# New load latencies in the latency model that orders the work of a hybrid decoder layer

### What is the reference?

```python
D_MODEL = 2048
BATCH = 4
SEQ = 2048
DEC_BATCH = 128
DEC_SEQ = 8
...
def hybrid_layer(x, gdn_conv, gdn_S, ssm_conv, ssm_h, p):
    B, L, _ = x.shape
    h = rmsnorm(x, p['attn_norm_w'])
    proj = h @ p['w_in'].astype(jnp.float32)
    offs = np.cumsum(SPLITS)[:-1].tolist()
    qkv_raw, z_g, b_raw, a_raw, z_s, xbc_raw, dt_raw = jnp.split(proj, offs, axis=-1)
    qkv, gdn_conv_new = causal_conv(qkv_raw, gdn_conv, p['gdn_conv_w'], None)
...
    o, gdn_S_new = gated_delta_chunked(q, k, v, g, beta, gdn_S.astype(jnp.float32))
    o = rmsnorm(o, p['gdn_norm_w']) * jax.nn.silu(z_g.reshape(B, L, GDN_HEADS, GDN_DV))
...
    xbc, ssm_conv_new = causal_conv(xbc_raw, ssm_conv, p['ssm_conv_w'], p['ssm_conv_b'])
...
    y, ssm_h_new = ssd_chunked(xs, dt, A, Bh, Ch, ssm_h.astype(jnp.float32))
...
    mix = jnp.concatenate([o, y], axis=-1)
    x = x + mix @ p['w_out'].astype(jnp.float32)
    h2 = rmsnorm(x, p['ffn_norm_w'])
    ff = jax.nn.silu(h2 @ p['w_gate'].astype(jnp.float32)) * (h2 @ p['w_up'].astype(jnp.float32))
    x = x + ff @ p['w_down'].astype(jnp.float32)
    return x, (gdn_conv_new, gdn_S_new, ssm_conv_new, ssm_h_new)
...
    y_prompt, st_p = trunk(x_prompt, z_gconv, z_gS, z_sconv, z_sh, p, final_norm_w)
    y_sample, st_s = trunk(x_sample, state_gdn_conv, state_gdn, state_ssm_conv, state_ssm, p, final_norm_w)
```

### What was edited?

Only numbers in the plan are changed. The lag from the issue of a weight block to its use goes from 9 us to 18, 27 and 17 us for the first three blocks; the later ones keep 9. For the states of the samples, the lag between issue and transfer goes from 1 to 2 us and the transfer on the model's `dma` engine from 5 to 7 us. The lag after `sin` goes from 5 or 6 to 8 or 9 us, that after `ssl` from 4.5 or 5 to 9.3 us. The stores keep their numbers, and no step is added or taken away.

```diff
--- before.py
+++ after.py
@@ -243,7 +243,7 @@
             if u == 0:
                 r = -500.0 + c
             for q in range(4):
-                w = [(L, ('w', k), 9.0)] if c == 0 and q == 0 else []
+                w = [(L, ('w', k), (18.0, 27.0, 17.0)[k] if k < 3 else 9.0)] if c == 0 and q == 0 else []
                 if q:
                     w.append((P, ('fm', u, j, c, q - 1)))
                 elif c:
@@ -698,18 +698,18 @@
         if h >= 3:
             w.append(('dma', ('sts', h - 3), 1.0))
         p.add(S, ('stl', h), 0.9, r, w)
-        p.add('dma', ('stl', h), 5.0, r, [(S, ('stl', h), 1.0)])
+        p.add('dma', ('stl', h), 7.0, r, [(S, ('stl', h), 2.0)])
     for g in (0, 1):
-        p.add(P, ('skt', g), 0.45, r, [(S, ('sin',), 5.0), (A, ('gend',))], 'R', (A, ('skt', g)))
+        p.add(P, ('skt', g), 0.45, r, [(S, ('sin',), 8.0), (A, ('gend',))], 'R', (A, ('skt', g)))
         p.add(A, ('sktq', g), 2.0, r, [(P, ('skt', g))])
         p.add(A, ('skt', g), 0.6, r, [(A, ('sktq', g))])
     p.add(A, ('slnk',), 0.6, r, [(A, ('sktq', 0)), (A, ('sktq', 1))], table='exp')
     p.add(V, ('slnk',), 0.6, r, [(A, ('slnk',)), (V, ('gend',))])
     p.add(A, ('skd',), 0.25, r, [(V, ('slnk',))], table='exp')
     for g in (0, 1):
-        p.add(V, ('sdte', g), 1.15, r, [(V, ('slnk',)), (S, ('sin',), 6.0)])
+        p.add(V, ('sdte', g), 1.15, r, [(V, ('slnk',)), (S, ('sin',), 9.0)])
         p.add(A, ('sdt', g), 1.25, r, [(V, ('sdte', g))], table='exp')
-        p.add(P, ('sgram', g), 0.9, r, [(S, ('sin',), 5.0), (V, ('sdte', g))], 'R', (V, ('snt', g)))
+        p.add(P, ('sgram', g), 0.9, r, [(S, ('sin',), 8.0), (V, ('sdte', g))], 'R', (V, ('snt', g)))
         p.add(V, ('snt', g), 0.7, r, [(P, ('sgram', g)), (A, ('sdt', g))])
     p.add(S, ('snto',), 0.6, r, [(V, ('snt', 0)), (V, ('snt', 1))])
     p.add(S, ('sub',), 0.6, r, [(S, ('snto',), 3.5), (P, ('y', 12, 15))])
@@ -721,9 +721,9 @@
     p.add(S, ('spo',), 0.6, r, [(V, ('sbase16', 3))])
     p.add(S, ('spb',), 0.4, r, [(S, ('spo',), 3.5)])
     for g in (0, 1):
-        p.add(P, ('svt', g), 0.45, r, [(S, ('sin',), 5.0), (A, ('slnk',))], 'R', (A, ('svt', g)))
+        p.add(P, ('svt', g), 0.45, r, [(S, ('sin',), 8.0), (A, ('slnk',))], 'R', (A, ('svt', g)))
         p.add(A, ('svt', g), 1.5, r, [(P, ('svt', g))])
-        p.add(P, ('sqt', g), 0.45, r, [(S, ('sin',), 5.0), (A, ('gend',))], 'R', (A, ('sqtq', g)))
+        p.add(P, ('sqt', g), 0.45, r, [(S, ('sin',), 8.0), (A, ('gend',))], 'R', (A, ('sqtq', g)))
         p.add(A, ('sqtq', g), 2.0, r, [(P, ('sqt', g))])
         p.add(P, ('sqk', g), 0.9, r, [(V, ('snt', g)), (P, ('sqt', g)), (A, ('sdt', g))], 'R', (V, ('sqk', g)))
         p.add(V, ('sqk', g), 1.3, r, [(P, ('sqk', g))])
@@ -763,7 +763,7 @@
             p.add(A, ('sf2', g), 0.3, r, [(V, ('sf1', g))], table='exp')
             p.add(V, ('sf3', g), 0.2, r, [(A, ('sf2', g))])
             p.add(A, ('sf4', g), 0.3, r, [(V, ('sf3', g))], table='exp')
-            w = [(A, ('sf4', g)), (S, ('sin',), 6.0)] + ([(P, ('str', 0))] if g else [(P, ('y', 12, 15))])
+            w = [(A, ('sf4', g)), (S, ('sin',), 9.0)] + ([(P, ('str', 0))] if g else [(P, ('y', 12, 15))])
             p.add(V, ('sf5', g), 1.15, r, w)
             p.add(P, ('str', g), 0.45, r, [(V, ('sf5', g))] + ([(S, ('smix', 0), 2.0)] if g else []), 'R', (A, ('str', g)))
             p.add(A, ('str', g), 0.6, r, [(P, ('str', g))])
@@ -793,24 +793,24 @@
         elif b >= 3:
             w.append(('dma', ('hns', b - 3), 1.0))
         p.add(S, ('hnl', b), 0.7, r, w)
-        p.add('dma', ('hnl', b), 5.0, r, [(S, ('hnl', b), 1.0)])
+        p.add('dma', ('hnl', b), 7.0, r, [(S, ('hnl', b), 2.0)])
     p.add(P, ('sbt',), 0.25, r, [(S, ('sbcl',), 3.5)], 'R', (A, ('sbt',)))
     p.add(A, ('sbt',), 0.4, r, [(P, ('sbt',))])
     p.add(P, ('scb',), 0.45, r, [(S, ('sbcl',), 3.5)], 'R', (V, ('scb',)))
     p.add(V, ('scb',), 0.4, r, [(P, ('scb',))])
     for g in (0, 1):
-        p.add(P, ('sxt', g), 0.45, r, [(S, ('ssl',), 4.5)], 'R', (V, ('sxt', g)))
+        p.add(P, ('sxt', g), 0.45, r, [(S, ('ssl',), 9.3)], 'R', (V, ('sxt', g)))
         p.add(A, ('sxs', g), 0.6, r, [(P, ('sxt', g))])
         p.add(V, ('sxt', g), 0.7, r, [(A, ('sxs', g))])
-    p.add(L, ('sae',), 2.5, r, [(S, ('ssl',), 4.5)])
+    p.add(L, ('sae',), 2.5, r, [(S, ('ssl',), 9.3)])
     p.add(P, ('alp',), 1.9, r, [(L, ('sae',))], 'R', (A, ('alp',)))
     p.add(A, ('alp',), 0.3, r, [(P, ('alp',))], table='exp')
     for q in range(4):
-        p.add(V, ('sme', q), 1.4, r + 2, [(S, ('ssl',), 5.0)])
+        p.add(V, ('sme', q), 1.4, r + 2, [(S, ('ssl',), 9.3)])
         p.add(A, ('smx', q), 0.62, r + 2, [(V, ('sme', q))], table='exp')
     for g in (0, 1):
         p.add(V, ('smd', g), 1.3, r + 2, [(A, ('smx', 2 * g + 1)), (A, ('smx', 2 * g)), (V, ('scb',))])
-        p.add(L, ('bz', g), 3.6, r, [(A, ('sbt',)), (S, ('ssl',), 4.5)] + ([(P, ('shu', 3, 3))] if g else []))
+        p.add(L, ('bz', g), 3.6, r, [(A, ('sbt',)), (S, ('ssl',), 9.3)] + ([(P, ('shu', 3, 3))] if g else []))
     for b in range(8):
         g = b // 4
         for s4 in range(4):
@@ -819,7 +819,7 @@
             if k >= 2:
                 w.append((P, ('syo', (k - 2) // 4, (k - 2) % 4)))
             elif k == 1:
-                w.append((S, ('ssl',), 4.5))
+                w.append((S, ('ssl',), 9.3))
             p.add(P, ('sht', b, s4), 0.45, r, w, 'R', (A, ('sht', b, s4)))
             p.add(A, ('sht', b, s4), 0.6, r, [(P, ('sht', b, s4))])
             w = [(A, ('sht', b, s4))]
```

### What did one profiled run look like?

One profiled execution on the slowest core, in us unless ns is written; L12 is line 12 of the kernel. 1 busy time (PEld: TensorE's weight loads), 2 busy tenths in 40 slices (PEclk: granted clock), 3 DMA queues, 4 the chain that ended last, 5 costly groups with the idle time before them and its releaser, 6 DMA issues.

```text
span 2847.2 us, 56898 instructions; the slowest of 8 cores (2826.7 to 2847.2 us)
## 1 busy us (share of the span) xinstructions
PE 2602.2 (91%) x18963; PEld 1736.2 (61%) x18963; DVE 1483.9 (52%) x3262; ACT 918.0 (32%) x2487; POOL 330.0 (12%) x278
## 2 busy tenths in 40 slices
PE   5789989999989999999679799999999999999997
PEld 4567767778767777777657545544544454445543
DVE  5666776776666667668555323344224422443145
ACT  5835454565545464445321201100000000000004
POOL 3000001001001001101122100101110111101102
PEclk9989999999989999999778789999999999999999
DMA  9544144254342455545557874756754676357643
GB/s 219 136 79 73 51 69 71 62 74 75 66 73 53 65 64 61 57 61 59 132 157 204 200 151 94 101 57 75 89 61 43 74 89 71 38 71 89 75 45 133
DMA packets 517414, 250.41 MB, mean 88 GB/s; under 512 B 364649, under 2 KB 488453, under 8 KB 513418
## 3 DMA queue, kind: packets, MB, share of 16 engines
q0 software_dynamic: 307152, 105.00, 33.9%
q1 hardware_dynamic: 209838, 140.73, 19.6%
q10 hardware_dynamic: 144, 1.05, 0.1%
HBM read 302.02 MB, written 49.71 MB: 124 GB/s over the span
## 4 chain that ended last, share of the span: by engine, by line
PE 80%; DVE 7%; DMA 4%; issue 4%; ACT 3%; SPq 1%; DVEq 0%; POOL 0%; ACTq 0%; POOLq 0%
PE pb L1351 13%; PE pb L1792 12%; PE pb L1788 12%; PE pb L1801 12%; PE pb L1767 4%; PE pb L1303 4%; PE pb L1385 4%; PE pb L1287 3%; PE pb L1293 3%; DVE tmb L2342 2%; PE pb L1624 1%; PE pb L1710 1%; DMA w<-w_in 1%; PE pb L1518 1%; PE pb L1656 1%
## 5 line engine op out<-in xcount | busy, mean ns | idle before, releaser
L1351 PE MATMUL pb<-hT,w 128*128 128x348 bf16 (+1 forms) x2976 | 517.1, 319 | 41.4 <-DVE K L2345 22.1
L1351 PEld LDWEIGHTS pb<-hT,w 128*128 128x128 bf16 x2976 | 290.8, 100 | 182.0 <-issue 48.9
L2342 DVE TENSOR_TENSOR fft<-sil,pb 128x512 bf16<-128x512 f32 x132 | 73.2, 554 | 605.9 <-PE pb L1792 605.9
L1788 PE MATMUL pb<-h2t,wg 128*128 128x512 bf16 (+1 forms) x2112 | 364.7, 326 | 0.0
L1792 PE MATMUL pb<-h2t,wu 128*128 128x512 bf16 (+1 forms) x2112 | 364.7, 326 | 0.0
L2316 ACT ACTIVATE sil<-pb 128x512 f32<-128x512 f32 x132 | 64.8, 491 | 928.9 <-PE pb L1788 928.9
L1801 PE MATMUL pb<-wd,fft 128*128 128x512 bf16 x1584 | 344.0, 379 | 0.7 <-DVE x L2342 0.7
L2342 DVE TENSOR_TENSOR x<-x,pb 128x512 f32<-128x512 f32 x396 | 269.7, 687 | 70.1 <-PE pb L1801 69.6
L1788 PEld LDWEIGHTS pb<-h2t,wg 128*128 128x128 bf16 x2112 | 179.4, 98 | 168.3
L1792 PEld LDWEIGHTS pb<-h2t,wu 128*128 128x128 bf16 x2112 | 178.9, 98 | 166.2
L1801 PEld LDWEIGHTS pb<-wd,fft 128*128 128x128 bf16 x1584 | 154.5, 98 | 185.3 <-issue 1.6
(11 more groups left out here) (391 smaller groups left out, 3853.0 us busy)
## 6 DMA issues: line engine op xcount, KB each, us to landing
w<-w_in POOLq DMA_DIRECT2D x52, 512.0 KB, 7.5
wg<-w_gate POOLq DMA_DIRECT2D x44, 512.0 KB, 7.2
wu<-w_up POOLq DMA_DIRECT2D x44, 512.0 KB, 9.6
wd<-w_down POOLq DMA_DIRECT2D x11, 2048.0 KB, 21.0
xs<-xin SPq DMA_DIRECT2D x17, 1024.0 KB, 7.6
xs<-xin SPq DMA_DIRECT2D x36, 256.0 KB, 2.8
y<-yb SPq DMA_DIRECT2D x9, 1024.0 KB, 4.2
gbc<-GRd SPq DMA_DIRECT2D x32, 256.0 KB, 3.8
```

Of the source, the lines that this page charges most:

```text
L1351: ins = pe.matmul(b[:, 0:n + 4], W3[:, kc, :], hT3[:, kc, t0:t0 + n + 4], start=(kc == 0), stop=(kc == 15))
L1788: ins = pe.matmul(b[:, 0:n], wg[:, kc, :], H2T3[:, kc, t0:t0 + n], start=(kc == 0), stop=(kc == 15))
L2342: done(dve.tensor_tensor(out, a, b, op), *what)
```

### How long did it take before?

| | |
|---|---|
| time, median of 3 | 2846.41 us (2843.71 to 2853.11) |
| profiled execution: time, span of the slowest core | 2848.82 us, 2847.2 us |
| spans of the 8 cores | 2826.7 to 2847.2 us |
| TensorE busy | 2602.2 us (91%) |
| VectorE, ScalarE, GpSimd busy | 1483.9, 918.0, 330.0 us |
| granted TensorE clock, slowest core | 0.945 of full speed |
| HBM read, written | 302.02 MB, 49.71 MB |

### Did it help?

New time over old: 0.9934, so faster.

The kernel after takes 2829.86 us against 2846.29 us before (medians). The ratio is 0.9934, with a 95% interval of 0.9909 to 0.9959: 18.8 us less, between 11.7 and 25.9. The ratio compares fast runs alone; two of the eight runs of the kernel after were slow ones (3195.71 and 3237.29 us) and lift its median. The profiled execution of the kernel after took 2827.38 us, with spans of 2799.2 to 2825.8 us on the 8 cores, and TensorE is busy 2587.6 us (92%) of the longest.

The account below looks back on a forecast made before the run. The planned part, to about 1640 us, was taken as bound by TensorE and its order of waits. Gains of 2 + 6 + 2 = 10 us minus some 3 us gave 7 us less, 2839 us, range 2818 to 2864.

Parts of the forecast that it names:

- faster as the likeliest outcome: Whole kernel: chance 0.45 of faster by over 0.3%, 0.30 of within 0.3%, 0.25 of slower by over 0.3%.
- a shorter wait for the first weight block: Start, before the first projection: TensorE stood 5.3 us; later first projections in its list were to win 2 us of it.
- the waits for their inputs: Samples: TensorE waited 8.1 us for ssl and 3.5 us for sin; longer lags were to win 6 of 11.6 us.
- that for the states: Samples: TensorE waited 17.7 us for one state block; the new numbers explain little of it, so 2 us won.
- steps pushed back: Samples: steps now pushed behind where they need not be were to cost some 3 us.
- the reordering of all 14 units: Strongest slower case: another pass kept, all lists change, one more wait like the 17.7 us gives 2864 us; slower chance 0.25.

### Why was the prediction right, and by which step it was not?

The kernel got faster: 2829.9 us against 2846.3, ratio 0.9934 (0.9909 to 0.9959). The forecast was 2839 us with a range of 2818 to 2864, faster as the likeliest outcome. The direction and the range held. The forecast gain of 7 us was under half of the measured 18.8, and the place of most of the gain was missed.

**The main cause.** Most of the gain comes from another order of the prompt units (the stretch from the first unit's last projection block, at about 120 us, to the last unit's, at about 1335 us), not from the loads whose lags were changed. With the changed kernel's order only up to that last projection block, and the old numbers behind it, the kernel took 15.4 us less than before (ratio 0.9946, 0.9927 to 0.9965). With the old order up to that block and the new one only behind it, it took 4.0 us less (0.9986, 0.9972 to 0.9999). The product of the two, 0.9932, is the whole change. With the new numbers of the samples but the old lags of the weight blocks it took 21.1 us less (0.9926, 0.9902 to 0.9950), so the new lags of the first weight blocks are not what won it. Idle TensorE in the prompt units fell from 107.4 to 97.3 us (median of the cores) in the changed kernel and to 95.0 us with its prompt order alone; between two kernels with the same prompt order it differed by 2.4 us.

**Why numbers of the samples reorder the prompts.** The search takes its priorities from a backward pass that starts at the model's end, and keeps the best of its turns. New numbers at the end change every turn's priorities from there back to the start. For a better prompt order the new numbers were neither enough nor needed. With all of them but another turn kept, idle TensorE in the prompt units was 107.9 us, as before. With all of the old numbers and 40 turns instead of 12, it was 86.7 us, and the kernel took 32.2 us less (0.9887, 0.9868 to 0.9905). So the order before left much to win, and the change replaced it by a better draw.

**Not every new draw wins.** With nothing but the lag of every weight block lowered from 9 to 8.5 us, another order was kept and the time did not change (1.0007, 0.9988 to 1.0026). In the table, "only the tail" has the new order behind the last projection block alone, "only the prompt order" has it ahead of that block alone, "another turn" has all new numbers with the eleventh turn kept, "40 turns" has the old numbers and a longer search, and "samples alone" has the new numbers without the new weight lags. The model, laid out under the new numbers, compares with the chip as follows. Each column is a difference from the kernel before in us: the last projection block and TensorE's last planned step in the model, then the last projection block and the start of the output projection on the chip (profiled execution, median of the cores), then the time by the ratio.

| kernel | model, last block | model, last step | chip, last block | chip, output projection | time |
|---|---|---|---|---|---|
| the change | -10.1 | -12.2 | -14.6 | -21.5 | -18.8 |
| only the tail | 0.0 | -1.4 | +3.9 | -1.9 | -4.0 |
| only the prompt order | -10.1 | -10.0 | -16.0 | -8.0 | -15.4 |
| weight lag 8.5 us | -11.1 | -11.8 | -5.6 | -4.9 | +2.0 |
| another turn | +6.8 | +4.8 | -1.8 | -6.1 | -6.0 |
| 40 turns | -18.3 | -18.5 | -31.9 | -32.2 | -32.2 |
| samples alone | -14.2 | -16.1 | -24.8 | -25.3 | -21.1 |

Apart from the 8.5 us lag, the model ranks the three kernels of the largest gains as the chip does (the change and the samples alone have intervals that overlap), and it is off by up to 14 us for a single kernel. The kernel with the old prompt order and the new tail has the very lists of before up to the last projection block, and its +3.9 us there is how far two profiled executions differ by themselves.

**The start.** The forecast counted 2 us from a shorter wait for the first weight block. That wait fell from 5.3 to 1.4 us on the slowest core, but no gain shows: idle TensorE up to the first unit's last block was 46.1 us before and 45.3 after, where two kernels with the same start differed by 2.5 us, and a new wait of 5.5 us for ScalarE stands in front of the same projection line. The forecast took the shorter wait for time won, and another wait filled it. Without the new lags for these blocks the kernel was as fast as with them (0.9926 against 0.9934, with intervals that overlap).

**The samples.** The forecast counted 6 us from the waits for their inputs, 2 us from that for the states, and took off 3 us for steps pushed back: 5 us. With only the part behind the last projection block planned anew the kernel took 4.0 us less (0.3 to 8.0), with 3.5 us less idle TensorE there. The mechanism held, and so did the net size; the terms did not, as they were all too small and cancelled. On core 0 the 9.2 us wait for `sg`, the last input of the state-space samples, is gone, and that for a state went from 17.5 to 12.9 us:

```profile
PE pb L1287 <- DMA hn<-st_s: 17.5, 1, 17.5
PE pb L1573 <- ACT jnk L1818: 15.8, 1, 15.8
PE pb L1287 <- DMA sg<-GRSd: 9.2, 1, 9.2
...
PE pb L1656 <- POOL sxz L3066: 3.2, 2, 2.0
```

```profile
PE pb L1573 <- ACT em L2129: 16.5, 1, 16.5
PE pb L1287 <- DMA hn<-st_s: 12.9, 2, 11.8
PE pb L1656 <- POOL sxz L3066: 10.1, 4, 4.0
...
PE pb L1287 <- DMA skq<-SCVd: 2.5, 1, 2.5
```

(core 0 before, then after, behind the last projection block.) Of the 13.8 us that these two waits lost, the waits for `sxz` took 6.9 us and that for `skq` 2.5 us back: 9.4 us, where the forecast had 3. The steps that go first instead have waits of their own. For the states the forecast counted 2 us; on core 0 that wait was 15.3 to 23.8 us in the four kernels with the old numbers behind the last projection block and 8.9 to 12.9 us in the four with the new ones. From that block to the output projection the four with the old numbers take 306 to 310 us and the four with the new ones 298 to 302 us (medians of the cores). So the samples' share may be nearer to the upper end of its interval than to 4.0 us; it is smaller than that of the prompt order all the same.

**The step that failed.** The forecast took all that could be won for idle time in front of loads with too short a lag, and added up 10 - 3 = 7 us from it. It named the reordering of all 14 units, but only as the way in which the kernel could get slower, "with nothing won". It is the same event that won 15.4 of the 18.8 us. That the time still fell inside the range is owed to the range, not to the sum. A search that keeps the best of 13 orders can fall either way when its numbers change, and the old order's 107.4 us of idle TensorE in the prompt units was room to gain as much as to lose. The forecast should have put a term of either sign on it, about as large as the spread between turns (20 us in the model, from the sixth turn of the new plan on).

In the traces the engines run their lists in order, so that one early wait holds all that is behind it. TensorE's wait for `sg` is there in all four kernels with the old numbers behind the last projection block (9.2, 7.4, 7.6 and 5.7 us on core 0) and absent in all four with the new ones, whatever prompt order came ahead. The Trainium skill, "PSUM — Partial Sum Buffer", section "Engine vs sequencer instructions", states that the queues of ScalarE, VectorE and GpSimd are strictly first in, first out, and that matmuls start and complete in program order. For TensorE these traces agree; the order of the other three queues was not looked at.

What stays open: which pairs of steps make one prompt order better than another on the chip, why the model gives the order of the 8.5 us lag 11.8 us that the chip does not, and what part of the gain goes through the granted clock. And the plans with old and new numbers were not drawn often enough to say whether new numbers give better prompt orders on average.

### What carries over to other kernels?

When an input of a scheduler changes, compare the whole order that comes out, and cut the time at steps that all versions share before giving the gain to the input that was changed; splicing the new order's head onto the old order's tail, and the other way round, splits it (15.4 and 4.0 of 18.8 us here). A search that keeps the best of a few scattered turns has a yield of its own: 40 turns instead of 12 with unchanged numbers gave 32.2 us, more than the new numbers gave. It has to be measured, as another order with 11.8 us less in the model gave nothing. Removing one wait in a chain of waits wins what is left after the next one: on core 0 the waits for loads behind the last projection block shrank by 11.3 us net of `skq`'s new 2.5 us, and that part became 5.0 us shorter.

### What did the runs show of the hardware that was not expected?

A load of 512 KB can take four times as long as another of the same size. The blocks of `w` land in 8.1 us in the median over the kernel after, but the first three of them in 29.2 us, and the first in 34.39 us on the slowest core. In those first 60 us the tile loads `xs` run beside them (core 0 after: queues, then issues with count, KB each and median us to landing):

```profile
q1 hardware_dynamic: 2513, 10.61, 63.2%
q0 software_dynamic: 10320, 1.70, 43.1%
...
xs<-xin SPq DMA_DIRECT2D x11, 1024.0 KB, 10.4
w<-w_in POOLq DMA_DIRECT2D x3, 512.0 KB, 29.2
```

The shares of the two queues (packets, MB, share of the 16 engines' time) add up to more than the whole span, so the engines are full. That the tile loads are what holds the weight blocks back is inferred from these shares; no run here moved the tile loads. The Trainium skill, "DMA: Bandwidth & Descriptors", section "Anatomy of one DMA — SWDGE (gpsimd) path", fits a load from GpSimd's queue by 2.0 us and 436 KB per us, which by that page is an estimate of 3.2 us for the 512 KB that are written, or 4.4 us for the 1 MB of float32 that is read for them. The trace has 8.1 us in the median over the kernel and 29.2 us where the engines are full, and the measurement decides.
